# Attention heads on one core: other places for the filling between scores and turns on TensorE

## The chip, the cores and the metric

The kernel runs on one core of one Trainium2 chip. The metric is the time of one execution in microseconds on the device. Of the kernel before there are three timed runs: 2145.66, 2146.02 and 2148.45 us, median 2146.02. One more execution was recorded by the hardware profiler.

## The reference, cut to what matters

The program computes two transformer-like blocks on 512 tokens of width 1024. The first is a gated delta rule mixer with a feed forward, the second a pooling layer and then a layer of differential attention, each with a convolutional feed forward. The change is in the attention layer alone, whose reference is:

```python
def _diff_attention(x, w_qkv, lq1, lk1, lq2, lk2, subln, w_o, cos, sin, layer_idx):
    b, s, _ = x.shape
    h, dh = DIFF_HEADS, HEAD_DIM
    q, k, v = jnp.split(x @ w_qkv, 3, axis=-1)
    q = _rope(q.reshape(b, s, 2 * h, dh), cos, sin).reshape(b, s, h, 2, dh) * (dh ** -0.5)
    k = _rope(k.reshape(b, s, 2 * h, dh), cos, sin).reshape(b, s, h, 2, dh)
    v = v.reshape(b, s, h, 2 * dh)
    ...
    def one_block(qb):
        sc = jnp.einsum('bqhce,bkhce->bhcqk', qb, k).astype(jnp.float32)
        p = jax.nn.softmax(sc, axis=-1)
        a = p[:, :, 0] - lam * p[:, :, 1]
        return jnp.einsum('bhqk,bkhe->bqhe', a.astype(v.dtype), v)

    o = lax.map(one_block, q_blocks).swapaxes(0, 1).reshape(b, s, h, 2 * dh)
    o = _rms_norm(o, subln, DIFF_SUBLN_EPS) * (1.0 - lam_init)
    return o.reshape(b, s, h * 2 * dh) @ w_o
```

There are 8 heads. Each has two score matrices of 64 channels; their softmaxes are subtracted with a weight, and the difference is multiplied with 128 value channels. Queries come in 4 blocks of 128.

## The kernel before, in words

All matrices are split into a high and a low part, and a product is three matmuls: high by high, high by low, low by high (lines 2361 to 2363 for the projections, 2856 to 2858 for the scores, 2904 to 2906 for the values). Every engine runs an order of work written out by hand and waits on semaphores; there is no scheduler.

The eight heads follow one another. For one head, and for each block q of 128 queries, the work goes around the engines. TensorE makes the two score matrices ("scores q", into banks 2 and 3 or 4 and 5, with 64 rows of the array for each of the two). VectorE takes the row maxima (line 2250) and negates them (2253). ScalarE takes the exponentials with their sums (1322). VectorE forms reciprocals (2273), the weight (2275), the weighted second softmax (2278) and the difference `a_sb` (2283). TensorE turns it ("turn q", four transposes, line 2388, into bank 6 or 7). ScalarE copies the high part `a_t_hi` (1328), and VectorE subtracts it for the low part `a_t_lo` (2259). When all four blocks are there, the value product follows ("pv", 12 matmuls), and ScalarE copies its result (`at_o_s`, 1353) and squares it (1354). TensorE sums the squares ("sums", 2912), GpSimd takes a power, TensorE spreads the rows ("rows"), and VectorE scales the head's output (2319).

There are two sets of scores banks, so the third scores wait for the exponentials of the first, and the fourth for those of the second (line 2878). The turns wait for VectorE: turn q for `a_sb` of its block, and also for `v_lo` or, for the third and fourth, for `a_t_lo` of the block two before, since the bank is the same (lines 2895 and 2896). VectorE's order in a head, which is ATT_DVE: maxima 0 and 1, the softmax of block 0, maxima 2, `v_lo`, softmax 1, maxima 3, softmax 2, `a_t_lo` 0, softmax 3, `a_t_lo` 1, a weight split (1407), `a_t_lo` 2 and 3, and then the rotation of the next head's k and q (`rope_turn`, 2200 to 2205, for which ScalarE makes four swap copies, 1299).

Between these steps TensorE has filling: the projections of the next head's k, q and v, 12 pieces per head. A piece (`quarter`, line 2365) is a quarter of a projection, two times three matmuls of 128x512. A table says how many pieces stand behind which step, ATT_FILL for heads 0 to 6 and ATT_LAST for head 7, which has pieces of the output projection (3 matmuls each) instead:

```python
for q in range(NC):
    if q >= 2:
        pe.wait_ge(t_act, step(ATT_ACT, f"exp{q - 2}", h))
    for c in range(2):
        s = split_product(bank(2 + 2 * (q % 2) + c), "q", "k", ...)
    s.then_inc(t_pe, 1)
    if q == 1:
        ...
        fill("v_turn")
        ...
    fill(f"scores{q}")
```

Behind the second scores come the filling of "v_turn", the turn of v, and the filling of "scores1". In head 0 one piece is taken ahead and one less stands at "scores1" (ATT_EARLY).

Of the kernel before, what the change touches and what calls it, by code (L numbers as in the profile page):

```python
# [208 lines left out]
ATT_DVE += ["turn_lo2", "turn_lo3", "mean", "scale", "lo"]  # L209


ATT_FILL = {"v_turn": 1, "scores1": 1, "scores2": 1, "scores3": 1, "turn0": 1, "turn1": 1, "turn2": 1, "turn3": 1, "pv": 1, "sums": 1, "rows": 2}
ATT_LAST = {"v_turn": 2, "scores1": 4, "scores2": 6, "scores3": 6, "turn0": 6, "turn1": 6, "turn2": 5, "turn3": 5, "pv": 6, "sums": 5, "rows": 5}
ATT_EARLY = "scores1"
assert sum(ATT_FILL.values()) == 12 and sum(ATT_LAST.values()) == KD * (H - 1)

# [23 lines left out]
def block_kernel(nc, a, out):  # L240
# [57 lines left out]
    with ctx:  # L298
# [2052 lines left out]
        def _(pe):  # L2351
# [508 lines left out]
            def att_head(stage, h, nxt):  # L2860
                filled = [0 if h else 1]

                def fill(name):

                    early = 1 if h == 0 and name == ATT_EARLY else 0
                    for _ in range((ATT_FILL if nxt else ATT_LAST).get(name, 0) - early):
                        if nxt:
# [78 lines left out]
```

## Time and profile before

| | |
|---|---|
| median of three timed runs | 2146.02 us |
| profiled execution | 2150.81 us |
| its span, first to last instruction | 2148.9 us |
| TensorE busy, whole span | 2097.3 us, 98% |
| VectorE busy, whole span | 1301.1 us, 61% |
| ScalarE busy, whole span | 895.2 us, 42% |
| attention heads, about | 1518 to 1770 us |

The table gives busy times of the whole program. In the heads they are different: VectorE has there its busiest stretch of the second half. Matmuls are pipelined, so a row of TensorE is shown for longer than the distance to the next one's start; the distance of starts is what a matmul costs.

### The profile page before, as it was taken

The numbers are of one execution on the slowest core, as the hardware profiler recorded it, in microseconds if no ns is written. First come the engines' busy times: TensorE is split into PE (matmuls) and PEld (weight loads), VectorE is DVE, ScalarE is ACT, GpSimd is POOL, SyncE is SP. The second block draws the span as 40 slices with busy tenths as digits, with TensorE's granted clock in tenths as the row PEclk, the third lists the DMA queues.
The fourth block names the chain that finished last, engine by engine and source line by source line (L and its number), as shares of the span: only waits on it lengthen the run. The fifth ranks groups of instructions, "written<-read, shape, count | busy, mean of one in ns | idle before, by whom it ended". The sixth has DMA issues, their size and how long they took to land.

```text
span 2148.9 us, 29314 instructions
## 1 busy us (share of the span) xinstructions
PE 2097.3 (98%) x10092; PEld 1726.9 (80%) x10092; DVE 1301.1 (61%) x1950; ACT 895.2 (42%) x1433; POOL 321.1 (15%) x251
## 2 busy tenths in 40 slices
PE   5999999999999899999999999999999999999999
PEld 4788888888888788888888888888777777888887
DVE  6777777777444544444567655534788867555422
ACT  3444444444332232232235545422666735545322
POOL 0232332323200544400110000011000000000000
PEclk8999999999999999999999999999999999999999
DMA  7343333334334344433332333333121122333222
GB/s 290 89 118 108 98 88 94 101 98 117 89 98 119 113 120 146 137 117 91 98 98 84 93 96 98 93 98 97 55 59 51 53 86 86 98 98 97 99 98 79
DMA packets 353456, 217.34 MB, mean 101 GB/s; under 512 B 7864, under 2 KB 335986, under 8 KB 351859
## 3 DMA queue, kind: packets, MB, share of 16 engines
q1 hardware_dynamic: 352579, 214.03, 33.4%
q0 software_dynamic: 288, 2.10, 0.3%
q8 instruction: 38, 0.62, 0.1%
q10 hardware_dynamic: 528, 0.40, 0.1%
q14 instruction: 23, 0.19, 0.0%
HBM read 212.31 MB, written 4.19 MB: 101 GB/s over the span
## 4 chain that ended last, share of the span: by engine, by line
PE 85%; DVE 9%; ACT 3%; issue 2%; DMA 1%; SPq 1%; POOL 0%; DVEq 0%; ACTq 0%; POOLq 0%
PE ps L2361 23%; PE ps L2363 23%; PE ps L2362 23%; PE ps L2537 4%; PE ps L2713 2%; PE ps L2714 2%; PE ps L2712 2%; PE ps L2388 1%; DVE w_lo L1407 1%; DMA ada<-w_ada 1%; DVE gd_v_s L1563 1%; DVE small L2250 1%; DVE a_sb L2283 1%; DVE a_t_lo L2259 1%; ACT at_swap L1299 1%
## 5 line engine op out<-in xcount | busy, mean ns | idle before, releaser
L2361 PE MATMUL ps<-h_hi,w_hi 128*128 128x512 f32 x1896 | 769.2, 406 | 7.9 <-DVE h_lo L1471 5.7
L2363 PE MATMUL ps<-h_hi,w_lo 128*128 128x512 f32 x1896 | 743.4, 392 | 0.0
L2362 PE MATMUL ps<-h_lo,w_hi 128*128 128x512 f32 x1896 | 742.1, 391 | 0.0
L1407 DVE TENSOR_TENSOR w_lo<-raw,w_hi 128x1024 fp32r<-128x1024 f32 x332 | 430.2, 1298 | 352.1 <-ACT w_hi L883 351.8
L883 ACT ACTIVATE w_hi<-raw 128x1024 fp32r<-128x1024 f32 x334 | 353.5, 1059 | 636.5 <-PE ps L2363 418.8
L2361 PEld LDWEIGHTS ps<-h_hi,w_hi 128*128 128x128 f32 x1896 | 358.9, 189 | 82.0 <-issue 17.2
L2363 PEld LDWEIGHTS ps<-h_hi,w_lo 128*128 128x128 f32 x1896 | 357.8, 189 | 77.7
L2362 PEld LDWEIGHTS ps<-h_lo,w_hi 128*128 128x128 f32 x1896 | 359.4, 190 | 65.2
L2361 PE MATMUL ps<-act_hi,w_hi 128*128 128x512 f32 x352 | 137.1, 389 | 0.0
L2363 PE MATMUL ps<-act_hi,w_lo 128*128 128x512 f32 x352 | 136.9, 389 | 0.0
L2362 PE MATMUL ps<-act_lo,w_hi 128*128 128x512 f32 x352 | 136.9, 389 | 0.0
L768 POOL TENSOR_TENSOR ada_s<-ada_s,ada_w 128x512 f32<-128x512 f32 x48 | 72.1, 1502 | 135.5 <-ACT ada_w L1068 133.3
L1984 DVE TENSOR_TENSOR tmp<-ps,sq_tmp 128x512 f32<-128x512 f32 x44 | 30.4, 691 | 90.0 <-PE ps L2363 83.4
L2363 PEld LDWEIGHTS ps<-act_hi,w_lo 128*128 128x128 f32 x352 | 66.1, 188 | 13.8
L2361 PEld LDWEIGHTS ps<-act_hi,w_hi 128*128 128x128 f32 x352 | 66.1, 188 | 13.7
L2362 PEld LDWEIGHTS ps<-act_lo,w_hi 128*128 128x128 f32 x352 | 66.1, 188 | 13.6
L1238 ACT ACTIVATE act_hi<-tmp 128x512 f32 x66 | 41.8, 633 | 74.0 <-DVE tmp L1999 51.6
L2712 PE MATMUL ps<-w_hi,act_hi 128*128 128x512 f32 x176 | 68.6, 390 | 0.0
L2714 PE MATMUL ps<-w_lo,act_hi 128*128 128x512 f32 x176 | 68.5, 389 | 0.0
L2713 PE MATMUL ps<-w_hi,act_lo 128*128 128x512 f32 x176 | 68.5, 389 | 0.0
L2004 DVE TENSOR_TENSOR tmp<-ps,sq_tmp 128x512 f32<-128x512 f32 x44 | 30.4, 691 | 59.6 <-PE ps L2363 59.6
L2012 DVE TENSOR_TENSOR act_lo<-tmp,act_hi 128x512 f32 x66 | 46.7, 707 | 20.3 <-ACT act_hi L1238 20.3
(400 smaller groups left out, 2773.9 us busy)
## 6 DMA issues: line engine op xcount, KB each, us to landing
raw<-ffn_w_up SPq DMA_DIRECT2D x88, 512.0 KB, 3.7
raw<-w_in SPq DMA_DIRECT2D x72, 512.0 KB, 3.7
raw<-w_ffn_in SPq DMA_DIRECT2D x44, 512.0 KB, 4.9
raw<-ffn_w_down SPq DMA_DIRECT2D x38, 512.0 KB, 3.6
ada_w<-w_ada SPq DMA_DIRECT2D x32, 512.0 KB, 4.2
raw<-diff_w_qkv SPq DMA_DIRECT2D x24, 512.0 KB, 3.7
ada<-w_ada SPq DMA_DIRECT2D x8, 1024.0 KB, 12.3
late_w<-w_ada_f SPq DMA_DIRECT2D x16, 512.0 KB, 3.8
```

Source lines behind the costliest of these rows:

```text
L768: nc.gpsimd.tensor_tensor(total, a, b, ADD).then_inc(ada_own, 1)
L883: nc.scalar.activation(w_hi[:, tile.slot], raw[:, tile.raw], ACT.Copy).then_inc(hi_ready, 1)
L1238: nc.scalar.activation(dyn(act_hi, 2 * i + j), tmp[:, 4 + j], ACT.Copy).then_inc(f_hi, 1)
L1407: nc.vector.tensor_tensor(w_lo[:, tile.slot], raw[:, tile.raw], w_hi[:, tile.slot].bitcast(F32), SUB)\
L2012: nc.vector.tensor_tensor(dyn(act_lo, 2 * i + j), gu, dyn(act_hi, 2 * i + j).bitcast(F32), SUB)\
L2361: nc.tensor.matmul(dst, w_hi[:, tile.slot, k], hi, start=first, stop=False)
L2362: nc.tensor.matmul(dst, w_hi[:, tile.slot, k], lo, start=False, stop=False)
L2363: return nc.tensor.matmul(dst, w_lo[:, tile.slot, k], hi, start=False, stop=last)
L2537: ins = nc.tensor.matmul(part(bank(b), n), part(lhs, n), part(rhs, n), start=True, stop=True)
L2712: nc.tensor.matmul(bank(b), hi, w[0][:, e], start=False, stop=False, skip_group_check=True)
L2713: nc.tensor.matmul(bank(b), lo, w[0][:, e], start=False, stop=False, skip_group_check=True)
L2714: last = nc.tensor.matmul(bank(b), hi, w[1][:, e], start=False, stop=k == KF - 1, skip_group_check=True)
```

## The change

One table has other numbers. The sum stays 12 pieces, and the steps themselves keep their order.

```diff
-ATT_FILL = {"v_turn": 1, "scores1": 1, "scores2": 1, "scores3": 1, "turn0": 1, "turn1": 1, "turn2": 1, "turn3": 1, "pv": 1, "sums": 1, "rows": 2}
+ATT_FILL = {"v_turn": 1, "scores1": 2, "scores3": 2, "turn1": 2, "turn3": 1, "pv": 1, "sums": 1, "rows": 2}
 ATT_LAST = {"v_turn": 2, "scores1": 4, "scores2": 6, "scores3": 6, "turn0": 6, "turn1": 6, "turn2": 5, "turn3": 5, "pv": 6, "sums": 5, "rows": 5}
```

The first place is TensorE's row in a middle head, from the turn of v (`at_v_f`) to the fourth scores (`at_k_hi` and so on); rows with `h_hi`, `h_lo` are filling. The wait t_act is the one for an exponential.

```order
 L2388 MATMUL ps<-cst,at_v_f 128x128 x3
+L2361 MATMUL ps<-h_hi,w_hi 128x512
+L2362 MATMUL ps<-h_lo,w_hi 128x512
+L2363 MATMUL ps<-h_hi,w_lo 128x512
...
 L2856 MATMUL ps<-at_k_hi,at_q_hi 128x512 [waits t_act]
 L2857 MATMUL ps<-at_k_lo,at_q_hi 128x512
...
-L2361 MATMUL ps<-h_hi,w_hi 128x512
-L2362 MATMUL ps<-h_lo,w_hi 128x512
-L2363 MATMUL ps<-h_hi,w_lo 128x512
...
 L2856 MATMUL ps<-at_k_hi,at_q_hi 128x512 [waits t_act]
```

The piece of six matmuls that stood between the third and the fourth scores stands in front of the third, behind the piece that was there (of six rows three are shown).

The second place is the last two turns of the same head (`a_sb`), which wait for VectorE.

```order
+L2361 MATMUL ps<-h_hi,w_hi 128x512
+L2362 MATMUL ps<-h_lo,w_hi 128x512
+L2363 MATMUL ps<-h_hi,w_lo 128x512
...
 L2388 MATMUL ps<-cst,a_sb 128x128 [waits t_dve]
 L2388 MATMUL ps<-cst,a_sb 128x128 x3
-L2361 MATMUL ps<-h_hi,w_hi 128x512
-L2362 MATMUL ps<-h_lo,w_hi 128x512
-L2363 MATMUL ps<-h_hi,w_lo 128x512
...
 L2388 MATMUL ps<-cst,a_sb 128x128 [waits t_dve]
```

The piece between the third and the fourth turn went in front of the third. The first two turns are moved in the same way: two pieces stand in front of them, none between. VectorE, ScalarE, GpSimd and the loads keep their rows.

## Rows read from the trace of the kernel before

**Rows 1.** Timeline of VectorE, middle head: start us, us, engine, line, op, tiles, idle before
```profile
1607.04 1.21 DVE L2250 TENSOR_REDUCE small<-ps 128x2 f32<-128x1024 f32 x1
...
1611.56 1.22 DVE L2250 TENSOR_REDUCE small<-ps 128x2 f32<-128x1024 f32 x1
...
1628.61 0.16 DVE L2311 TENSOR_SCALAR small<-ps 128x4 f32<-128x4 f32 x1 [1.71 <-PE ps L2912]
1629.92 0.69 DVE L2200 TENSOR_TENSOR at_rot<-ps,at_cos 128x512 f32<-128x512 f32 x1 [1.14 <-ACT at_swap L1299]
...
1635.65 1.21 DVE L2250 TENSOR_REDUCE small<-ps 128x2 f32<-128x1024 f32 x1
```

**Rows 2.** Stretch of that head: us, busy PE PEld DVE ACT POOL, clock, DMA
```profile
1607.00:1636.00 29.00, 28.33 (x143) 20.82 (x142) 25.09 (x46) 19.18 (x37) 1.01 (x1) 1.00 0.19 55
```

**Rows 3.** Chain that ended last, same stretch: start us, us, engine, tile, line
```profile
1621.97 1.21 DVE a_t_lo L2259 x2
...
1623.22 0.50 PE ps L2904
...
1626.29 0.66 ACT at_o_s L1353
```

**Rows 4.** Waits of TensorE's weight loads, 1515 to 1765: us, times, longest
```profile
PEld ps L2361 <- issue: 9.0, 25, 0.4
PEld ps L2904 <- DVE a_t_lo L2259: 5.1, 8, 0.7
```

**Rows 5.** Timeline of TensorE, head 7
```profile
1722.39 0.60 PE L2388 MATMUL ps<-cst,at_v_f 128*128 128x128 f32 x4
...
1725.66 0.51 PE L2856 MATMUL ps<-at_k_hi,at_q_hi 64*128 64x512 f32 x2
```

**Rows 6.** Timeline of VectorE, head 7
```profile
1721.49 1.22 DVE L2250 TENSOR_REDUCE small<-ps 128x2 f32<-128x1024 f32 x1
...
1726.69 1.23 DVE L2250 TENSOR_REDUCE small<-ps 128x2 f32<-128x1024 f32 x1 [0.59 <-PE ps L2858]
```

**Rows 7.** Timeline of TensorE, the middle head of rows 1
```profile
1607.94 0.60 PE L2388 MATMUL ps<-cst,at_v_f 128*128 128x128 f32 x4
...
1610.33 0.40 PE L2857 MATMUL ps<-at_k_lo,at_q_hi 64*128 64x512 f32 x2
1610.56 0.40 PE L2858 MATMUL ps<-at_k_hi,at_q_lo 64*128 64x512 f32 x2
1610.90 0.50 PE L2361 MATMUL ps<-h_hi,w_hi 128*128 128x512 f32 x1
1611.24 0.40 PE L2362 MATMUL ps<-h_lo,w_hi 128*128 128x512 f32 x1
...
1620.98 0.63 PE L2388 MATMUL ps<-cst,a_sb 128*128 128x128 f32 x4 [0.15 <-DVE a_t_lo L2259]
```

**Rows 8.** Timeline of TensorE, head 0
```profile
1521.59 0.60 PE L2388 MATMUL ps<-cst,at_v_f 128*128 128x128 f32 x4
```

**Rows 9.** Timeline of VectorE, head 0
```profile
1524.36 1.22 DVE L2250 TENSOR_REDUCE small<-ps 128x2 f32<-128x1024 f32 x1
```

**Rows 10.** Timeline of ScalarE, the middle head
```profile
1611.07 0.21 ACT L1322 ACTIVATION_READ_ACCUMULATOR prob<-ps,small 128x1 f32 x1
...
1615.53 0.60 ACT L1328 ACTIVATE a_t_hi<-ps 128x512 fp32r<-128x512 f32 x1 [1.07 <-PE ps L2388]
1616.52 0.69 ACT L1322 ACTIVATE prob<-ps,small 128x512 f32<-128x512 f32 x1 [0.39 <-DVE small L2253]
```

**Rows 11.** Two stretches elsewhere, columns as in rows 2
```profile
740.00:745.00 5.00, 1.68 (x5) 1.22 (x6) 3.07 (x5) 1.35 (x3) 4.72 (x4) 0.50 0.00 0
...
1768.00:1780.00 12.00, 8.80 (x34) 5.31 (x33) 10.58 (x16) 9.00 (x15) 0.00 (x0) 1.00 0.26 75
```

**Rows 12.** Timeline of TensorE behind the first of these stretches
```profile
745.43 0.63 PE L2363 MATMUL ps<-h_hi,w_lo 128*128 128x512 f32 x1
745.85 0.63 PE L2361 MATMUL ps<-h_hi,w_hi 128*128 128x512 f32 x1
```

## The prediction

> **What bounds the kernel now.** The page puts TensorE at 98% busy, so the first question is whether it sets the pace where the change lies, in the attention heads. I read four views in this order: busy times of one middle head, the waits of TensorE's weight loads, the chain of waits over that head, and the rows of VectorE and TensorE one after another.
>
> A middle head takes 28.6 us: its first row maximum starts at 1607.04, that of the next at 1635.65 [rows 1]. In about that stretch TensorE is busy nearly all the time at a granted clock of 1.00 [rows 2]. But the busy time counts pipelined matmuls, whose starts stand 0.23 us apart (1610.33, 1610.56) though each is shown for 0.40 [rows 7]. The waits tell more: in the eight heads TensorE stops for VectorE's `a_t_lo` before the value product (5.1 us in 8 waits), besides 25 stops called "issue" of about 0.36 us [rows 4]. So TensorE has slack.
>
> The chain says whose time it is [rows 3]. From the maximum of the third scores (1611.56, [rows 1]) VectorE has no gap to the last two `a_t_lo` (1621.97). The value product starts at 1623.22, when they are done; ScalarE's `at_o_s` waits for its end; four swap copies follow, and VectorE takes up `at_rot` at 1629.92 and runs without a gap to the next head's first maximum. Between 1626.9 and 1629.92 VectorE is idle for 1.71 and 1.14 us [rows 1], but those two waits end with work that itself starts from the value product. Therefore a delay of VectorE anywhere between the first maximum and `a_t_lo` should reach the next head whole.
>
> **The change part by part.** No instruction is added or removed. On TensorE, in heads 0 to 6, three pieces of filling (a piece is 6 matmuls of 128x512) change places. The other engines keep their order, and head 7 has a table of its own that is not touched.
>
> *The third scores go behind one more piece.* In heads 1 to 6 the sequence is now: turn of v, 12 matmuls of filling, third scores, fourth scores. It was 6 matmuls, third scores, 6 matmuls, fourth scores. VectorE's third maximum has to wait for the third scores' end. In the middle head the last of these began at 1610.56 and took 0.40 [rows 7], so they were there at 1610.96, while VectorE came to the maximum at 1611.56: 0.60 us of cover. With 6 matmuls more (6 x 0.23 = 1.38 us) that cover is gone and 0.78 us of wait stands over. A better figure need not be guessed, because head 7 already runs just this sequence, with 12 matmuls between the turn of v and the third scores. There the turn starts at 1722.39 and the third scores at 1725.66 [rows 5]; VectorE's third maximum starts at 1726.69 after an idle 0.59 us, 5.20 us after the first maximum at 1721.49 [rows 6]. In the middle head these two are 4.52 us apart (1611.56 - 1607.04, [rows 1]). The turn follows the first maximum by 0.90 us in both (1607.94 [rows 7], 1722.39). So each of the six heads loses 5.20 - 4.52 = 0.68 us: 6 x 0.68 = 4.1 us.
>
> *Head 0* has one piece less at that place, since a piece was taken ahead: before, none stood between the turn (1521.59, [rows 8]) and the third scores, now one does. By head 7's distance, 1726.69 - 1722.39 = 4.30, less 6 x 0.23, the maximum comes 2.92 us after the turn, at 1524.51; it stood at 1524.36 [rows 9]. Cost 0.15 us.
>
> *The fourth scores directly behind the third.* They need the second exponential, whose sums ScalarE has read at 1611.28 in the middle head (1611.07 + 0.21, [rows 10]), and would now start near 1612.0, counted on from head 7's distance between turn and third scores, 3.27, and 0.8 for the third scores. So this wait isn't reached. They end earlier than before, and the fourth maximum has no use for that.
>
> *First and second turns together.* Two pieces now stand ahead of the first turn. Counting on from the fourth scores' end: 12 matmuls with the switch, 1612.8 to 1615.7, then the turn, which takes 0.63 like the fourth one [rows 7]. ScalarE's copy of it started at 1615.53 and would start near 1616.35, taking 0.6 us, and be done at 1616.95; the fourth exponential follows it in ScalarE's queue and cannot begin before VectorE's late maximum, 1616.52 + 0.68 = 1617.20 [rows 10]. So the copy still fits, by 0.25 us. The second turn needs VectorE's second `a_sb`. A short wait there costs nothing, since ScalarE's copy of the second turn stands behind the fourth exponential.
>
> *Third and fourth turns together.* The third waits for VectorE's first `a_t_lo`, the fourth for the second; both come 0.68 later. The fourth started at 1620.98 [rows 7] and now would at 1621.66. The piece that stood between them is done earlier, so TensorE idles from about 1619.9 to 1621.66, some 1.8 us. That is slack moved, not time lost: behind the fourth turn stands the same piece and then the value product, as before, and the product still waits for the last `a_t_lo`, 0.68 later.
>
> *What is saved on TensorE.* Each change between the scores' 64-row and the filling's 128-row matmuls costs a stop: after the third scores the starts run 1610.56, 1610.90, 1611.24 instead of 0.23 apart, 0.22 us more [rows 7]; the way into the scores I take at the same price. One way out and one way in disappear in each of seven heads: 7 x 2 x 0.22 = 3.1 us of TensorE time. I count it at nothing, since the chain runs over VectorE there [rows 3]; were TensorE the bound, it would be the gain (rival 2). The Trainium skill, page "TensorEngine Tiling (Array Packing)", section "Tiling Modes", says that a change of tiling mode drains TensorE. The trace agrees that there is a stop, with 9.0 us of idle weight load in 25 such places [rows 4]. By that rule alone the change is a gain.
>
> *Sum:* 4.1 + 0.15 = +4.2 us. The profiled execution took 2150.8 us (span 2148.9 and 1.9 around it) and would take 2155.0. It lies 4.8 above the median of the timed runs, 2146.02, to which I add the same 4.2: 2150.2 us. Bounds on the 0.68 per head: the count by cover and matmuls says 0.78, 4.8 us in all; below, nothing is lost if VectorE's later waits take it up (rival 1); above, a second lag would come on top (rival 3). I take head 7's figure, since it is the same sequence measured.
>
> **The rivals.**
>
> 1. *The delay is swallowed.* VectorE has 2.85 us of waits per head after the value product (1.71 + 1.14), more than the 0.68. For it: the size. Against: the chain shows that both end with ScalarE and TensorE work that starts from the value product. Time: no change in heads 1 to 6, 2146.2 us. Chance 0.12.
>
> 2. *TensorE is the bound after all, and the kernel gets faster.* For it: 98% busy, the saved drains. It decides only if the value product and the scores no longer wait for VectorE. Against: 5.1 us of such waits [rows 4]. Time: 2146.0 - 3.1 = 2142.9 us. Chance 0.06.
>
> 3. *ScalarE's queue adds to it.* The first turn's copy comes 0.82 us later (1616.35 against 1615.53) and has 0.25 us of room ahead of the fourth exponential. If that room is smaller than I count, the exponential slips, and past about 0.6 us (VectorE's other work ahead of it) so does the chain. If the 0.82 of the copy came on top of the 0.68: 6 x 1.5 + 0.15 = 9.2, 2155.2 us. For it: a thin margin. Against: the exponential has slack of its own. Chance 0.05.
>
> 4. *The clock falls.* The new stop ahead of the fourth turn, 1.8 us, is longer than any in these heads. At 740 to 745 us, after TensorE had done 5 instructions in 5 us, the granted clock was 0.50, the 1.2 GHz level, and matmuls stood 0.42 us apart [rows 11, 12]. If it fell in each head, the 18 matmuls of the piece and the value product behind would cost 18 x 0.19 = 3.4 us more: 6 x 3.4 + 4.2 = 25, 2171 us. Against: at 1768 to 1780, with TensorE busy only 8.80 of 12 us, the clock stayed at 1.00, the 2.4 GHz level [rows 11]. Chance 0.03. The Trainium skill, page "TensorE: Matmul & The Clock Gate", section "Why this matters for your kernels", warns that idle gaps between bursts of matmuls bring the slow clock back; by that rule alone a change that gathers TensorE's idle time into one gap is a risk.
>
> **How the numbers follow.** Forecast 0.74, rivals 0.12, 0.06, 0.05, 0.03. A measurement of this kernel can tell about 0.2%, 4.3 us, from no change. The forecast of 4.2 lies on that bound: of its 0.74 I give 0.40 to slower and 0.34 to the same. Slower: 0.40 + 0.05 + 0.03 = 0.48. Same: 0.34 + 0.12 and a fifth of rival 2, 0.47. Faster: 0.05. The timed runs of before lie between 2145.66 and 2148.45, so the forecast's own range is 2148.5 to 2152.5; to leave out no more than 2 in 10 it reaches down to rival 1 and up part of the way to rival 3: 2146.1 to 2153.5.
>
> **What would show it.** Right: in heads 1 to 6 VectorE waits some 0.6 us for the third scores, heads are 29.3 us long, TensorE's weight load waits near 1.8 us ahead of the fourth turn, the 25 "issue" waits fall by 7, and head 7 is as long as before. Wrong: head length still 28.6 (rival 1), shorter (rival 2), ScalarE's fourth exponential starting later than 0.2 us after the fourth maximum (rival 3), a granted clock under 1.00 in the heads (rival 4).

## The result and the profile after

In one comparison on one chip, nine runs each, the kernel after took 2153.82 us (median; 2150.28 to 2155.13) and the kernel before 2149.43 (2145.66 to 2154.18). The ratio is 1.0024, 95% interval [1.0015, 1.0033]: slower by 0.24%. Forecast was +4.2 us, and the medians differ by 4.4. The time itself lies 3.6 us above the predicted 2150.2 and 0.3 above the range, because the three runs of the kernel before that were known then are the three lowest of its nine.

The added time is easiest to find if the trace is cut at the first row maximum of head 0 and of head 7. The first rows here are of VectorE in the kernel before, the second of the kernel after.

```profile
1519.84 1.22 DVE L2250 TENSOR_REDUCE small<-ps 128x2 f32<-128x1024 f32 x1
```

```profile
1517.43 1.21 DVE L2250 TENSOR_REDUCE small<-ps 128x2 f32<-128x1024 f32 x1
...
1723.29 1.21 DVE L2250 TENSOR_REDUCE small<-ps 128x2 f32<-128x1024 f32 x1
```

Before, heads 0 to 6 took 1721.49 [rows 6] less 1519.84, 201.65 us; after, 1723.29 - 1517.43 = 205.86. The difference is +4.21. From head 7's maximum to the end of the span it is 427.41 us in both. All that the change does to the time lies between these two rows. What lies ahead of 1517 differs from execution to execution (below).

VectorE in a middle head of the kernel after; these rows answer to [rows 1]:

```profile
1606.10 1.21 DVE L2250 TENSOR_REDUCE small<-ps 128x2 f32<-128x1024 f32 x1
...
1611.32 1.23 DVE L2250 TENSOR_REDUCE small<-ps 128x2 f32<-128x1024 f32 x1 [0.62 <-PE ps L2858]
...
1621.65 1.28 DVE L2259 TENSOR_TENSOR a_t_lo<-ps,a_t_hi 128x512 fp32r<-128x512 f32 x2
...
1628.35 0.16 DVE L2311 TENSOR_SCALAR small<-ps 128x4 f32<-128x4 f32 x1 [1.70 <-PE ps L2912]
1629.66 0.69 DVE L2200 TENSOR_TENSOR at_rot<-ps,at_cos 128x512 f32<-128x512 f32 x1 [1.14 <-ACT at_swap L1299]
...
1635.39 1.21 DVE L2250 TENSOR_REDUCE small<-ps 128x2 f32<-128x1024 f32 x1
```

The third maximum has the new wait, 0.62 us for the third scores, and stands 5.22 us behind the first (4.52 before). The waits after the value product are still 1.70 and 1.14, so they did not swallow anything. The head takes 29.29 us instead of 28.61.

The chain of waits over that head shows the new link:

```profile
1610.79 0.23 PE ps L2857 x2
1611.03 0.27 PE ps L2858 x2
1611.32 1.24 DVE small L2250
...
1621.73 1.21 DVE a_t_lo L2259 x2
1622.98 0.50 PE ps L2904
...
1626.03 0.67 ACT at_o_s L1353
```

From 1621.73 on it is the chain of [rows 3], 0.24 us earlier on the clock of the trace, in a head that began 0.94 earlier. Ahead of the third maximum it now runs over TensorE's third scores and the filling in front of them.

TensorE in the same head, which answers to [rows 7]:

```profile
1606.99 0.60 PE L2388 MATMUL ps<-cst,at_v_f 128*128 128x128 f32 x4
...
1610.29 0.50 PE L2856 MATMUL ps<-at_k_hi,at_q_hi 64*128 64x512 f32 x2
...
1611.10 0.40 PE L2856 MATMUL ps<-at_k_hi,at_q_hi 64*128 64x512 f32 x2
...
1614.74 1.03 PE L2388 MATMUL ps<-cst,a_sb 128*128 128x128 f32 x8
...
1618.57 0.63 PE L2388 MATMUL ps<-cst,a_sb 128*128 128x128 f32 x4
1620.74 0.63 PE L2388 MATMUL ps<-cst,a_sb 128*128 128x128 f32 x4 [1.55 <-DVE a_t_lo L2259]
```

The third scores start 3.30 us behind the turn of v (3.27 in head 7 before, [rows 5]), the two early turns are one row of eight, and TensorE stands still before the fourth turn. The waits in the heads (1515 to 1775 us) of the kernel after, us, times, longest, answer to [rows 4]:

```profile
PEld ps L2388 <- DVE a_t_lo L2259: 12.3, 7, 1.8
...
PEld ps L2361 <- issue: 6.3, 18, 0.4
PEld ps L2904 <- DVE a_t_lo L2259: 5.1, 8, 0.7
...
DVE small L2250 <- PE ps L2858: 4.2, 7, 0.6
```

The 25 stops called "issue" have become 18 and TensorE has 2.7 us less of them, yet the program is longer: it waits 12.3 us for `a_t_lo`. Its granted clock did not fall over these waits: it is 1.00, the 2.4 GHz level, over heads 0 to 6 together, and in the stretch of the middle head, columns as in [rows 2]:

```profile
1606.00:1635.40 29.40, 27.45 (x142) 20.85 (x142) 24.88 (x46) 19.15 (x37) 1.01 (x1) 1.00 0.19 54
```

### The profile page after: what moved, and what is told of

It reads as the page before. It is cut to its first block, busy times and chain, and to the rows that moved or that the text cites. A ratio compares the mean times of both kernels' runs of the same rounds, so it can differ in the third digit from the quotient of the medians.

```text
span 2150.7 us, 29314 instructions
## 1 busy us (share of the span) xinstructions
PE 2090.3 (97%) x10092; PEld 1724.9 (80%) x10092; DVE 1300.8 (60%) x1950; ACT 894.7 (42%) x1433; POOL 323.1 (15%) x251
## 3 DMA queue, kind: packets, MB, share of 16 engines
HBM read 212.31 MB, written 4.19 MB: 101 GB/s over the span
## 4 chain that ended last, share of the span: by engine, by line
PE 86%; DVE 8%; ACT 2%; issue 2%; DMA 1%; SPq 1%; POOL 0%; DVEq 0%; ACTq 0%; POOLq 0%
PE ps L2361 24%; PE ps L2363 24%; PE ps L2362 23%; PE ps L2537 4%; PE ps L2713 2%; PE ps L2714 2%; PE ps L2712 2%; PE ps L2388 1%; DMA ada<-w_ada 1%; DVE gd_v_s L1563 1%; DVE small L2250 1%; DVE a_t_lo L2259 1%; ACT at_swap L1299 1%; DVE a_sb L2283 1%; DVE w_lo L1407 1%
## 5 line engine op out<-in xcount | busy, mean ns | idle before, releaser
L1322 ACT ACTIVATE prob<-ps,small 128x512 f32<-128x512 f32 x64 | 43.3, 685 | 39.4 <-DVE small L2253 39.4
```

The costliest lines, as they stand in the source:

```text
L1322: e = nc.scalar.activation(prob[:, q % 2, c], bank(2 + s), ACT.Exp, bias=small[:, S_NEG + s:S_NEG + s + 1], scale=0.125, accum_out=small[: ...
```

## The experiments

In each trace the same two maxima were taken. "0 to 7" is the time between them, "rest" from the second to the end of the span, and "head" the median length of heads 1 to 6. The time is a median, the ratio is against runs of the kernel before on the same chip. Of e5 and e6 there is one run each, so only their traces are compared.

| run | head | 0 to 7 | rest | time, us | ratio |
|---|---|---|---|---|---|
| before | 28.61 | 201.65 | 427.41 | | |
| after | 29.29 | 205.86 | 427.41 | 2153.82 | 1.0024 [1.0015, 1.0033] |
| e8_after_again | 29.3 | 205.79 | 427.47 | 2152.38 | 1.0012 [1.0003, 1.0021] |
| e1_scores_only | 29.28 | 205.84 | 427.46 | 2153.2 | 1.0019 [1.0009, 1.0029] |
| e2_turns_only | 29.1 | 205.08 | 427.50 | 2151.75 | 1.0011 [1.0001, 1.0022] |
| e3_pair_no_delay | 28.6 | 201.47 | 427.52 | 2150.0 | 1.0008 [0.9997, 1.0020] |
| e4_one_more_ahead | 30.65 | 215.25 | 427.44 | 2163.05 | 1.0070 [1.0050, 1.0089] |
| e5_first_pair | 29.09 | 204.71 | 427.49 | 2147.26, one run | |
| e6_second_pair | 28.6 | 201.32 | 427.45 | 2149.21, one run | |
| e7_early_rope | 28.23 | 201.71 | 428.59 | 2146.79 | 0.9998 [0.9989, 1.0008] |
| e9_early_rope_pair | 28.22 | 201.62 | 428.59 | 2147.22 | 1.0005 [0.9994, 1.0015] |
| e10_early_rope_rows | 27.76 | 200.77 | 428.35 | 2148.76 | 1.0000 [0.9991, 1.0009] |
| e11_early_rope_head0 | 27.75 | 195.84 | 428.36 | 2144.69 | 0.9977 [0.9968, 0.9986] |

**The scores alone.**

```diff
-"scores1": 1, "scores2": 1, "scores3": 1,
+"scores1": 2, "scores3": 1,
```

> The scores' part of the change alone: the piece between the third and fourth scores goes in front of the third; the turns keep a piece each. Theory (VectorE's row maxima wait for the third scores, and its chain sets the pace): the whole cost is here. From the first row maximum of head 0 to that of head 7 the trace showed 201.65 us before and 205.86 us with the whole change; this kernel shows 205.9 +/- 0.3, VectorE waits about 0.6 us for the third scores in heads 1 to 6, and the time is 4.2 us (0.20%) above before. Rival A (the new stop of TensorE between the third and fourth turn costs): below 203. Rival B (TensorE is the bound, saved switches are a gain): below 201.65.

Measured: 0 to 7 takes 205.84 us, +4.19. This part alone costs all that the change costs.

**The turns alone.**

```diff
-"scores3": 1, "turn0": 1, "turn1": 1, "turn2": 1, "turn3": 1,
+"scores3": 2, "turn1": 2, "turn3": 1,
```

> The turns' part alone: pieces in front of the first and the third turn, none between the first and second or third and fourth; the third and fourth scores keep a piece between them. Theory: nothing on the chain, 201.65 +/- 0.2 us from the first maximum of head 0 to that of head 7, no change in time, though TensorE's weight loads stand more than 1 us ahead of the fourth turn in each head. Rival A (that stop costs): 203 us or more, and the time up by 2 us or more.

Measured: 205.08, +3.43, against my expectation that this part costs nothing. ScalarE and then VectorE in the middle head of this kernel, whose first maximum is at 1605.45:

```profile
1615.30 0.60 ACT L1328 ACTIVATE a_t_hi<-ps 128x512 fp32r<-128x512 f32 x1 [2.43 <-PE ps L2388]
1615.80 0.68 ACT L1322 ACTIVATE prob<-ps,small 128x512 f32<-128x512 f32 x1
```

```profile
1617.27 0.17 DVE L2273 RECIPROCAL small<-small 128x2 f32<-128x2 f32 x1 [0.20 <-ACT prob L1322]
1618.86 0.69 DVE L2259 TENSOR_TENSOR a_t_lo<-ps,a_t_hi 128x512 fp32r<-128x512 f32 x1
1620.79 1.29 DVE L2259 TENSOR_TENSOR a_t_lo<-ps,a_t_hi 128x512 fp32r<-128x512 f32 x2
```

The last of these rows in the kernel before:

```profile
1621.89 1.28 DVE L2259 TENSOR_TENSOR a_t_lo<-ps,a_t_hi 128x512 fp32r<-128x512 f32 x2
```

ScalarE's first copy comes 9.85 us behind the first maximum, before 8.49 (1615.53 - 1607.04, [rows 1, 10]): one piece later, 6 x 0.23. The fourth exponential stands behind it in ScalarE's queue and starts without idle time at +10.35 instead of +9.48. It is 0.87 late, and the last two `a_t_lo` start at +15.34 instead of +14.85 (1621.89), 0.49 late, like the head (0.48). Two waits add up to this. VectorE's reciprocal for the fourth block waits for the exponential's sums and starts at +11.82 instead of +11.54. The rest, some 0.2, comes ahead of the last `a_t_lo`, as far as the starts show: ScalarE's copies of the last two turns stand behind its swap copies in the same queue and start 0.85 later (+14.71 instead of +13.86). The room of 0.6 us that the prediction gave the exponential is borne out on the first way (0.87 - 0.28); the second was not in its count. This is rival 3's mechanism, and it is real where it stands alone.

**Each pair of turns.** First the first two, then the last two:

```diff
+"scores3": 2, "turn1": 1, "turn2": 1, "turn3": 1,
```

```diff
+"scores3": 1, "turn0": 1, "turn1": 2, "turn3": 1,
```

> Of the turns' part the first two turns alone: two pieces ahead of the first turn, none between it and the second; everything else as before. The turns' part alone had cost 0.48 us per head, 205.08 us between the first maxima of heads 0 and 7 against 201.65. Theory now: ScalarE copies the first turn ahead of the fourth exponential in its queue, the copy comes 1.4 us later, and with the third maximum not delayed it pushes the exponential: the whole 205.1 +/- 0.2 is here. Rival (the idle stop ahead of the fourth turn costs): 201.65 here.

> The last two turns alone: two pieces ahead of the third turn, none between it and the fourth; everything else as before. Theory (the cost of the turns' part lies with the first turn and ScalarE's queue): 201.65 +/- 0.2 us between the maxima, with an idle weight load of over 1 us ahead of the fourth turn in each head that costs nothing. Rival (that stop costs): 205.1.

Measured: 204.71 and 201.32, both outside the +/- 0.2 that I had given (0.39 and 0.33 below its middle). In heads 1 to 6 the two are what the theory says, 29.09 us a head (29.1 in e2) and 28.6 (28.61 before), so the cost of the turns is with the first pair. What misses lies in head 0, which took 30.08 and 29.75 us. VectorE waits there for a weight split whose transfer comes late, 0.28 us in e5 and 0.41 in e6, against 0.67 in the kernel before and in e2.

e6 does not test a long stop: TensorE's weight loads stand only 0.7 us ahead of its fourth turn, not the over 1 us that I expected. That the gathered stop is free, as the prediction had it, is shown by e1 and the kernel after. From one to the other the waits for `a_t_lo` ahead of the turns grow from 3.9 to 12.3 us, and 0 to 7 by 0.02 us.

**Third and fourth scores together, without the delay.**

```diff
-"scores2": 1, "scores3": 1,
+"scores3": 2,
```

> Third and fourth scores together, but no piece more in front of them: the piece goes behind the fourth, ahead of the first turn. TensorE loses one way out of and one way into the 64-row mode per head, as in the change, and the third scores are as early as before. Theory: 201.65 +/- 0.2 us between the maxima, time as before; the about 0.36 us stops called issue fall from 25 to 18. Rival B (TensorE is the bound): up to 3.1 us less, 198.6.

Measured: 201.47, ratio not told from 1; the 0.18 us less are all in head 0, heads 1 to 6 are as before. TensorE's waits in the heads, first of the kernel before, then of this one:

```profile
PEld ps L2856 <- ACT prob L1322: 3.9, 7, 0.8
```

```profile
PEld ps L2856 <- ACT prob L1322: 9.5, 14, 0.8
...
PEld ps L2361 <- issue: 6.3, 18, 0.4
```

The 18 stops are those of the kernel after: the change of rows is saved here too. But the scores now wait 14 times for an exponential, 9.5 us in all, where before it was 7 times and 3.9. What TensorE saves it spends waiting. Rival 2 falls.

**One piece more in front of the third scores.**

```diff
-"scores1": 2, "scores3": 2,
+"scores1": 3, "scores3": 1,
```

> The whole change with one piece more in front of the third scores (3 in place of 2 behind the turn of v, 1 in place of 2 behind the fourth scores). Theory: each piece more in front of the third scores delays VectorE by its whole length, 6 x 0.23 = 1.38 us per head in seven heads, on top of the change: 205.86 + 9.7 = 215.5 +/- 1 us between the maxima, and the time 13.9 us (0.65%) above before. Rival C (VectorE's idle 2.85 us behind the value product take part of a delay up): less than 211.

Measured: 215.25, and 0.7% slower. A head is 1.36 us longer than after, one piece of 6 x 0.23 = 1.38. VectorE's row in this kernel:

```profile
DVE small L2250 <- PE ps L2858: 13.8, 8, 2.0
```

The longest wait grew from 0.6 to 2.0, by the same 1.4. The delay goes through to the next head whole, and rival 1 falls.

Rival 4 showed itself in this kernel. In head 0 the fourth turn starts at 1528.80 after an idle 1.55 us of TensorE, as in the kernel after, and behind it the granted clock was 0.50, the 1.2 GHz level; the filling's matmuls stood 0.43 us apart (1530.49, 1530.92):

```profile
1529.00:1532.00 3.00, 3.00 (x10) 2.52 (x10) 2.88 (x5) 0.91 (x2) 0.00 (x0) 0.50 0.27 80
```

It was back before the value product's second matmul, and the head came out no longer for it (31.37 us, 30.07 + 1.38 = 31.45 by the theory). In the kernel after the same stops left the clock at 1.00. Why it fell in this one head was not tried.

**The change again**, in a second comparison: 205.79 in the trace.

> The changed kernel once more, beside runs of the kernel before on the same chip. Theory: the change costs 4.2 us, ratio 1.0020; the 5.2 us of the first comparison (1.0024) and the time outside the range come from the spread of the program's first 100 us from run to run, so 205.9 +/- 0.1 us between the maxima again and 427.4 behind, while what stands ahead of the heads differs by some us from the other run. Rival (another cost of about 1 us outside the heads): ratio 1.0024 or more, with more than 427.4 behind or a longer stretch ahead of the heads.

The two ratios, 1.0024 and 1.0012, lie about the 1.0020 that the traces give (4.21 of 2149); both intervals hold that figure. Of the spread only a part lies in the first 100 us, against my expectation (last section).

**The other end of the chain: an earlier rotation.** If VectorE's chain sets a head's length, work taken off its end must shorten it. `swap_q` is a buffer of its own, ScalarE's swap of the next head's queries goes ahead of the key's high part, and VectorE's rotation goes to the place where it waited 1.71 us; the wait of 1.14 us was for that swap [rows 1]:

```diff
+at["swap_q"] = sb("at_swap_q", [P, T], ...)
...
+rope_swap(stage, 1, 2 * h + 3)      # ScalarE, ahead of the key's high part
...
-rope_swap(stage, 1, 2 * h + 3)
...
+rope_turn(stage, 1, 2 * h + 3)      # VectorE, behind the key's low part
...
-rope_turn(stage, 1, 2 * h + 3)
```

> The kernel before, with the table of before, and the rotation of the next head's q taken off the path behind the value product: its four swap copies go to a buffer of their own, ahead of the value product's copies on ScalarE, and VectorE rotates q ahead of the sums. Theory (the path from the third maximum over the value product, the swap copies and the rotation to the next head's first maximum sets the head's length): about 1 us less per head, 194.6 +/- 2 us between the maxima, 7 us (0.33%) off the time; then TensorE's own work, with waits of about 3 us per head left, is close to the bound. Rival (TensorE is the bound already): 201 or more, no change in time.

Measured: heads of 28.23, 0.38 shorter, far less than the 1 us expected, and head 0 took 32.27 us (30.00 before), so that 0 to 7 gained nothing. ScalarE in head 0 of this kernel:

```profile
1531.68 1.06 ACT L884 ACTIVATE w_hi<-raw 128x1024 fp32r<-128x1024 f32 x1 [3.38 <-DMA raw<-diff_w_qkv]
1532.77 2.39 ACT L1300 ACTIVATE at_swap_q<-ps 32x512 f32<-32x512 f32 x4
```

The swap stands behind a weight split that waits 3.38 us for its transfer, and the copies of the value product stand behind the swap. So TensorE is idle for 3.40 us ahead of the sums of this head, and behind that its granted clock was 0.50 from about 1538.3 to 1541.7. The head lost by both.

In the other heads the wait of the scores for the queries' low part (`PEld ps L2856 <- DVE at_q_lo L2210: 4.2, 7, 0.9` in both kernels) is gone, and the scores wait 22 times for nothing but "issue" (9 times and 3.2 us before):

```profile
PEld ps L2858 <- issue: 7.9, 22, 0.4
```

VectorE's third maximum waits 0.35 us for the third scores and comes 4.96 behind the first (4.52 before): VectorE is earlier, and finds TensorE late. From the third maximum to the next head's first VectorE gained 0.82 us (23.27 instead of 24.09), and 0.44 of that it gave back here.

**With the pair of scores, and with other rows.** With TensorE nearer to the bound, saved changes of rows might count: e9 adds the table of e3. And e10 adds to that one piece moved from "rows" to "sums", VectorE's split ahead of the queries' low part, and v ahead of the output's low part.

```diff
-"scores2": 1, "scores3": 1, ... "sums": 1, "rows": 2
+"scores3": 2, ... "sums": 2, "rows": 1
...
+split(Tile(after + 2))
+rope_lo(2 * h + 3, "q")
...
+v_tile(stage)                       # ahead of ao_lo
```

> The early rotation of q together with the third and fourth scores side by side and no piece more in front of them. With the early rotation alone a middle head took 28.24 us, and TensorE reached the next head's scores without a wait: there it is the bound. Theory: the switch saved, about 0.4 us a head, which was worth nothing in the kernel before, is now worth up to that, 27.8 to 28.2 us per middle head, the time about 5 us (0.2%) below before. Rival (the saving is lost again in a wait for the second exponential): 28.2 or more.

> As the run before, and a piece more between the sums and the rows (2 and 1 in place of 1 and 2), where TensorE waited 0.7 us for GpSimd; on VectorE the last weight split comes ahead of the rotation's low part and v ahead of the head's low output, so that the first maximum waits for less. Theory (TensorE's work with its waits is the bound now): 27.3 +/- 0.4 us per middle head, the time 8 to 11 us (0.4 to 0.5%) below before. Rival (VectorE's chain over the scaled output takes over): 28 or more.

Measured: e9 has the heads of e7 to 0.05 us, so the saved changes are worth nothing here either. That is the rival's time (28.2 or more), but not its mechanism: the scores wait only twice for an exponential, 1.6 us in all, and where the saving went is not shown. In e10 the heads are 27.76, shorter by 0.46, though not the 27.3 expected; which of its three moves does it was not tried. But head 0 took 34.20 and ate the gain; the time is that of the kernel before, not 8 to 11 us less. The swap is late in this head as in e7, and TensorE's clock did the rest. TensorE in head 0, and then a stretch behind this row in e10 and in the next kernel, e11:

```profile
1543.90 1.47 PE L2914 MATMUL ps<-cst,at_o_sq 128*128 128x1 f32 x8 [3.44 <-ACT at_o_sq L1356]
```

```profile
1545.00:1550.00 5.00, 5.00 (x13) 4.02 (x14) 2.37 (x4) 0.63 (x1) 1.92 (x1) 0.50 0.39 112
```

```profile
1545.00:1550.00 5.00, 5.00 (x30) 3.63 (x29) 4.26 (x7) 1.04 (x2) 0.00 (x0) 1.00 0.07 18
```

Behind an idle 3.44 us the granted clock was 0.50, the 1.2 GHz level, and the two pieces between the sums and the rows ran at 0.43 us a matmul. VectorE waited 4.11 us for the rows there, 1.01 in the other heads.

**Head 0 in the old order.** Only head 0 is changed against e10: the swap goes ahead of the split that waits for a transfer, and the last split stays behind the output's low part.

```diff
+if nxt and h == 0: rope_swap(stage, 1, 2 * h + 3)   # ahead of the split
...
+if h:
     split(Tile(after + 2))
```

> As in the run with early rotation and the other order of the rows, but head 0 keeps nearly the old order: its swap of the queries stands on ScalarE ahead of the split that waits for a transfer, and the last split of its weights stays behind the low output. If the 34.2 us of head 0 come from that split standing in front of the swap, head 0 takes 30 us or less than a microsecond more, heads 1 to 6 stay at 27.76 us, the first maxima of heads 0 and 7 lie about 196.6 us apart (201.65 in the kernel before), the rest stays at 428.4 us (427.4), and the whole is some 4 us, 0.2 per cent, shorter than before. Rival: the loss of head 0 comes from the earlier rotation's own work in a head where VectorE also splits the output weights; then head 0 stays at 32 us or above, the distance at 199 or more, and the time is that of the kernel before.

Measured: 0.9977 [0.9968, 0.9986], faster than the kernel before and, by the two ratios, than the kernel after. ScalarE in head 0 of this kernel:

```profile
1534.60 2.40 ACT L1300 ACTIVATE at_swap_q<-ps 32x512 f32<-32x512 f32 x4 [0.79 <-PE ps L2371]
1537.21 1.06 ACT L884 ACTIVATE w_hi<-raw 128x1024 fp32r<-128x1024 f32 x1 [0.21 <-DMA raw<-diff_w_qkv]
```

The swap starts 16.00 us behind the first maximum of head 0 (1518.60), in e7 19.67 (1532.77 - 1513.10). TensorE is idle for 0.88 us ahead of the sums instead of 3.44, and its clock stays at 1.00. Two rows of head 0 went back at once, so how much of its 4.66 us each of them and the clock are worth is not shown. Head 0 takes 29.54, heads 1 to 6 27.55 to 27.76, and 0 to 7 is 5.81 us shorter than before. The rest is 0.95 longer: in head 7 the third maximum waits 1.47 us for the third scores and comes 6.08 us behind the first (5.20 before). So the trace gives -4.9 us and the medians (2144.69 against 2148.9 on that chip) -4.2. The middle head of e11, VectorE:

```profile
1628.60 0.69 DVE L2329 TENSOR_TENSOR at_o_n<-at_o_s,ps 128x512 f32<-128x512 f32 x1 [1.01 <-PE ps L2396]
1629.99 0.69 DVE L2197 TENSOR_TENSOR at_v_f<-ps,sq_tmp 128x512 f32<-128x512 f32 x1 [0.70 <-PE ps L2371]
...
1631.19 1.22 DVE L2257 TENSOR_REDUCE small<-ps 128x2 f32<-128x1024 f32 x1
```

VectorE's 2.85 us of waits behind the value product have become 1.71, and both end with TensorE. That TensorE would bound next is argued from this, not tried.

## Why the prediction was right and wrong

- *What bounds.* Right. TensorE is 97% busy and became freer by 2.7 us of stops; the program became longer by what VectorE lost. e4 shows the delay passing one to one. e7 shows the gain when VectorE's end of the chain is shortened, and how little slack TensorE has, which the prediction left without a number: of 0.82 us only 0.38 came through. In e10 and e11 TensorE's rows changed too, so their gain is not VectorE's alone.
- *0.68 us per head, 0.15 in head 0.* Right in heads 1 to 6: 29.3 against 28.6, 4.14 us in all. In head 0 the third maximum came 4.70 behind its first instead of 4.52, near the forecast, but the head is only 0.07 longer, 30.07 against 30.00, since VectorE waited 0.56 us instead of 0.67 for the split behind the transfer. Together +4.21; that it meets the forecast of 4.2 to a hundredth is luck, since that wait ranges from 0.28 to 0.67 us over these traces. Head 7, which already ran the sequence, was a better source than the count of matmuls (4.8).
- *First and second turns at nothing.* The sum was right, the reason holds only in company. After the change the copy and the fourth exponential stood here:

```profile
1615.38 0.60 ACT L1328 ACTIVATE a_t_hi<-ps 128x512 fp32r<-128x512 f32 x1 [1.15 <-PE ps L2388]
1616.29 0.69 ACT L1322 ACTIVATE prob<-ps,small 128x512 f32<-128x512 f32 x1 [0.31 <-DVE small L2253]
```

  That is 9.28 and 10.19 behind the first maximum; the prediction's working gives 9.31 and 10.16. The exponential still waits for VectorE, with 0.31 us to spare where 0.25 was forecast. Alone (e2) the turns' part costs 3.43 us. So the two parts, 4.19 and 3.43 by themselves, make 4.21 together: they are two delays side by side that meet at the same `a_t_lo`, and the larger one counts. The prediction's working has the late maximum in it (1616.52 + 0.68), but I did not draw from it that the turns are free only because of the scores, and so I expected nothing of e2.
- *Third and fourth turns, saved changes of rows.* Right: 12.3 us of waiting in 7 heads, 1.8 the longest as forecast; 18 stops instead of 25.
- *Clock.* Right for this kernel, with the clock at 1.00. But the risk was real: in e4 the clock fell behind the same stop in head 0. The reason given against it, a stretch at 1768 to 1780 with the clock at 1.00, did not exclude that.
- *The time and its range.* This step failed: "It lies 4.8 above the median of the timed runs, 2146.02, to which I add the same 4.2: 2150.2 us", with a range whose own part came from the three runs' 2145.66 to 2148.45. Nine runs of the kernel before have a median of 2149.43, and those three are the lowest of the nine; 29 runs beside the experiments have 2148.58 (2143.92 to 2152.88). With 2149.43 as the base the forecast is 2153.6; measured 2153.82. The base was mis-sized by 3.4 us, nearly the size of the effect, and the range around it was too narrow. The profiled execution at 2150.81, which I set aside, had pointed that way: from it the forecast is 2155.0, 1.2 too high. That the effect lies at the bound of what can be told held: one comparison gives 1.0024, the other 1.0012.

## What to carry to other kernels

Before an edit is costed by the sum of its parts, ask where the delays meet: parts that run side by side to the same wait cost the larger one, and a part that looks free may be free only under the other. A busy share of 98% said less than who waits for whom; that was tested by a longer delay at one end of the chain and less work at the other. One head was enough to hide a gain in six: there a copy stood behind a transfer, TensorE stood idle and its clock fell, until that head got its old order back. For effects near 0.2% cut the trace at fixed instructions on both sides of the change, and take the base from all executions known, the profiled one included, with a range as wide as they are.

## What the hardware showed that I had not expected

The spread between executions of one kernel is about as large as this effect, and the traces place it ahead of the heads: the first maximum of head 0 lies anywhere from 1513.1 to 1519.9 us, while the 427.41 to 427.52 us behind head 7 repeat within 0.11 in nine traces with the old rotation. Three places are seen if the matmuls of two traces are compared one by one. The first is the start-up, where the kernel before falls 4.7 us behind the kernel after in the first 100 us. TensorE's granted clock differs there; columns as in [rows 2], the kernel before and then the kernel after, whose programs are alike there (the clock is a mean of its two levels, 0.50 and 1.00):

```profile
20.00:40.00 20.00, 13.12 (x45) 7.08 (x44) 13.48 (x9) 3.48 (x6) 2.57 (x1) 0.81 0.90 335
40.00:60.00 20.00, 17.05 (x66) 13.69 (x67) 14.77 (x23) 8.26 (x11) 0.00 (x0) 0.77 0.34 128
```

```profile
20.00:40.00 20.00, 12.61 (x50) 5.32 (x47) 15.11 (x13) 4.75 (x9) 2.57 (x1) 0.85 0.93 345
40.00:60.00 20.00, 18.89 (x79) 15.30 (x80) 16.71 (x24) 10.07 (x17) 0.00 (x0) 0.90 0.35 126
```

The second is near 915 us, where the kernel after has 14 matmuls of TensorE in 5 us and e5 has 24. The clock of e5 at the start is that of the kernel after, and its heads begin 4.1 us earlier; 2.3 of these are lost here. The kernel after, then e5:

```profile
915.00:920.00 5.00, 3.03 (x14) 2.19 (x13) 3.71 (x4) 2.54 (x3) 2.75 (x3) 1.00 0.21 58
```

```profile
915.00:920.00 5.00, 5.00 (x24) 4.14 (x23) 3.10 (x5) 1.89 (x3) 0.23 (x1) 1.00 0.64 186
```

The third is at 1130 to 1133 us, where the kernel after loses another 1.6 us against e5. The granted clock fell there, again the kernel after and then e5:

```profile
1130.00:1135.00 5.00, 3.90 (x11) 2.41 (x11) 5.00 (x9) 4.67 (x9) 0.00 (x0) 0.79 0.00 0
```

```profile
1130.00:1135.00 5.00, 5.00 (x23) 4.09 (x23) 4.90 (x9) 3.90 (x7) 0.00 (x0) 1.00 0.00 0
```

Of the nine traces with the old rotation seven have this fall and lose 1.6 us to e5 there; e4 and e5 have neither. Why the start, the stop and this fall differ from one execution to the next was not tried and stays open.
